# Decode attention and its weight loads on one Trainium2 core: compressor loads issued between chunk loads, transposes and sums in another order, value sums in four column groups

**Profile.** The page is one execution under the profiler, slowest core; times in us unless marked ns, Lnnn a source line. Parts: engine busy times, 40 slices in busy tenths (PEclk is TensorE's granted clock), DMA queues, the critical chain, the costliest instruction groups (busy, mean ns, idle before and its releaser), DMA issues. The chain is left out here.

```text
span 2083.0 us, 37313 instructions
## 1 busy us (share of the span) xinstructions
PE 1906.3 (92%) x13931; PEld 1463.1 (70%) x13931; DVE 833.1 (40%) x1950; ACT 684.8 (33%) x1500; POOL 104.4 (5%) x250
## 2 busy tenths in 40 slices
PE   5999978898889899999999999699999699999898
PEld 3776436444677655566777777499997499999776
DVE  2000225447343376653444444411114645544554
ACT  2011100024112376653444444311114345454433
POOL 0000000000000000002111110000000011111000
PEclk7999989999998699999999999799999699999999
DMA  8544110265631200015666664312223122322222
GB/s 289 176 162 163 41 42 11 75 200 193 204 142 44 78 13 2 1 56 186 184 187 187 196 192 132 102 61 81 81 82 116 41 82 81 100 81 81 91 95 82
DMA packets 189417, 229.76 MB, mean 110 GB/s; under 512 B 21639, under 2 KB 142412, under 8 KB 189011
## 3 DMA queue, kind: packets, MB, share of 16 engines
q1 hardware_dynamic: 180350, 198.92, 29.7%
q0 software_dynamic: 8960, 29.37, 4.5%
HBM read 212.72 MB, written 23.85 MB: 114 GB/s over the span
## 5 line engine op out<-in xcount | busy, mean ns | idle before, releaser
L218 PE MATMUL ps<-h_high,up_split_weights 128*128 128x272 f32 x1408 | 236.2, 290 | 6.5 <-DVE h_low L206 6.5
L218 PEld LDWEIGHTS ps<-h_high,up_split_weights 128*128 128x128 f32 x1408 | 200.1, 190 | 6.6 <-issue 6.6
L1607 PE MATMUL ps<-dc_segments_fm,cmp_w_sb 64*128 64x128 f32 x2048 | 147.1, 283 | 0.1
L218 PE MATMUL ps<-h_low,up_split_weights 128*128 128x272 f32 x704 | 146.1, 289 | 0.0
L1607 PEld LDWEIGHTS ps<-dc_segments_fm,cmp_w_sb 64*128 64x128 f32 x2048 | 124.7, 187 | 20.9 <-issue 20.9
L2529 PE MATMUL ps<-ffn_out_split_weights,ffn_out_split_lhs 128*128 128x512 f32 x528 | 125.9, 398 | 1.5 <-DVE ffn_out_split_lhs L2603 1.5
L617 PE MATMUL ps<-h_fm,weights 128*128 128x272 f32 x512 | 124.2, 402 | 1.6 <-ACTq L672 1.6
L1727 POOL DMA_DIRECT2D weights<-in_cache_cmp_kv x112 | 60.4, 539 | 1191.6 <-issue 1191.6
L617 PEld LDWEIGHTS ps<-h_fm,weights 128*128 128x128 f32 x512 | 98.0, 194 | 30.9 <-issue 7.6
L2529 PEld LDWEIGHTS ps<-ffn_out_split_weights,ffn_out_split_lhs 128*128 128x128 f32 x528 | 99.9, 191 | 25.0 <-issue 2.7
L218 PEld LDWEIGHTS ps<-h_low,up_split_weights 128*128 128x128 f32 x704 | 111.6, 190 | 0.0
(11 more groups left out here) (476 smaller groups left out, 3232.9 us busy)
## 6 DMA issues: line engine op xcount, KB each, us to landing
slc_pages<-in_cache_slc_kv SPq DMA_DIRECT2D x256, 128.0 KB, 2.2
weights<-in_cache_cmp_kv POOLq DMA_DIRECT2D x112, 256.0 KB, 3.6
weights<-in_w_in SPq DMA_DIRECT2D x13, 2048.0 KB, 8.4
weights<-in_w_up SPq DMA_DIRECT2D x44, 512.0 KB, 4.8
ada_rest_weights<-in_w_ada SPq DMA_DIRECT2D x16, 1024.0 KB, 7.4
mlstm_fm_then_residual<-in_state_C SPq DMA_DIRECT2D x8, 1024.0 KB, 6.3
out_s_C<-c_new SPq DMA_DIRECT2D x8, 1024.0 KB, 8.7
win_rows<-in_cache_win_kv SPq DMA_DIRECT2D x16, 512.0 KB, 3.6
```

The lines of the kernel that those rows point to most:

```text
L218: last = pe.matmul(out(half), a[:, k, c0:c0 + P], b[:, k, half * HALF:(half + 1) * HALF], start=k == 0 and n == 0, stop=k == KT - 1 and n ...
L1607: last = pe.matmul(out[:, :, self.wide * h:self.wide * (h + 1)], s.w1[AD * o:AD * (o + 1), kv, at].rearrange("p a e -> p (a e)"), self.xt[ ...
```

**Timings so far.**

- median of three runs: 2080.47 us
- profiled execution, own time: 2084.62 us
- its span: 2083.0 us
- mean granted TensorE clock: 0.938 of full
- TensorE matmul busy: 1906.3 us (92%)
- TensorE weight load busy: 1463.1 us (70%)
- VectorE busy: 833.1 us (40%)
- ScalarE busy: 684.8 us (33%)
- GpSimd busy: 104.4 us (5%)

**Computes.**

```python
def nsa_sample(q, gates, qpos, kv_cmp, kv_slc, kv_win, past_kv, cmp_w1, cmp_pe, cmp_w2):
    ...
    out = nsa_block(q, gates, qpos, compress(full_cmp, cmp_w1, cmp_pe, cmp_w2), to_blocks(full_slc), win, win_pos)

def compress(kv, w1, pe, w2):
    ...
    first = jnp.einsum('bnskgd,ksde->bnkge', seg[:, :-1], w1[:, :CMP_STRIDE])
    second = jnp.einsum('bnskgd,ksde->bnkge', seg[:, 1:], w1[:, CMP_STRIDE:])
    hid = jax.nn.gelu(first + second + pe_bias[:, None, :])
    return jnp.einsum('bnkge,kef->bnkgf', hid, w2)

def nsa_block(...):
    p_c = masked_softmax(jnp.einsum('bqgrd,bjgd->bgrqj', qg, cmp_kv[:, :, 0]), ...)
    o_c = jnp.einsum('bgrqj,bjgd->bqgrd', p_c, cmp_kv[:, :, 1])
    imp = jnp.einsum('bgrqj,js->bgqs', p_c, coverage(n_cmp, n_slc))
    ...                                    # the 16 best blocks of 64 rows
    p_s = masked_softmax(s_s, mask_s)      # selected rows
    o_s = jnp.einsum('bgrqkl,bgqkld->bqgrd', p_s, sel[..., 1, :])
    p_w = masked_softmax(...)              # window of 512 rows
    o_w = jnp.einsum('bgrqw,bwgd->bqgrd', p_w, win_kv[:, :, 1])
    o = g[..., 0:1] * o_c + g[..., 1:2] * o_s + g[..., 2:3] * o_w
```

**Modification.** The ten compressor loads (`w1`, `pe_rows`, `w2`) are issued three, three and four at a time ahead of chunks 2, 3 and 4. In decode attention groups of transposes and groups of compressor sums come two in a row, scores stand after the sums, and the copies of ScalarE and VectorE are put in the matching order. The value sums alternate between partitions 0 to 63 (even terms) and 64 to 127 (odd terms), and the last transpose is multiplied by two stacked identities (`fold`), which adds the halves.

```diff
@@ -1302,14 +1302,17 @@
             sp.dma_start(rope[:], a["rope"]).then_inc(small_in, 16)
             sp.dma_start(a["s_win"][0, :, 0:WIN - NT].rearrange("b w x g d -> b w (x g d)"),
                          a["cache_win_kv"][0, :, NT:WIN].rearrange("b w x g d -> b w (x g d)")).then_inc(s.new_stored, 16)
-            for odd in range(2):
-                for kv in range(2):
-                    for half in range(2):
-                        sp.dma_start(s.w1[AD * odd:AD * (odd + 1), kv, :, half, :],
-                                     a["cmp_w1"][0, kv, STRIDE * half:STRIDE * (half + 1)].rearrange("s d e -> d s e")).then_inc(s.small_in, 16)
-            sp.dma_start(s.pe_rows[:], a["cmp_pe"][0].rearrange("x s d -> (x s) d")).then_inc(s.small_in, 16)
-            sp.dma_start(s.w2[:], a["cmp_w2"][0].rearrange("x e f -> e x f")).then_inc(s.small_in, 16)
+            def load_compress(first, end):
+                for n in range(first, end):
+                    odd, kv, half = n // 4, n // 2 % 2, n % 2
+                    sp.dma_start(s.w1[AD * odd:AD * (odd + 1), kv, :, half, :],
+                                 a["cmp_w1"][0, kv, STRIDE * half:STRIDE * (half + 1)].rearrange("s d e -> d s e")).then_inc(s.small_in, 16)
+
             for c in range(2, CHUNKS):
+                load_compress(3 * (c - 2), min(3 * (c - 1), 8))
+                if c == CHUNKS - 1:
+                    sp.dma_start(s.pe_rows[:], a["cmp_pe"][0].rearrange("x s d -> (x s) d")).then_inc(s.small_in, 16)
+                    sp.dma_start(s.w2[:], a["cmp_w2"][0].rearrange("x e f -> e x f")).then_inc(s.small_in, 16)
                 sp.wait_ge(w_split, PIECES * (c - 1))
                 ring.load(sp, c % 2, matrix(w_in, O_AQ + 512 * c), after=(raw_used, c - 1))
             for n, name in enumerate(names):
@@ -1952,7 +1955,8 @@
         imp = sb("importance", [QR, 2, NBLK + 1])
         top = sb("top8", [QR, 8])
         at_wait = sb("at_wait", [QR, 4])
-        o_tm = sb("output_rows", [QR, 2 * AD])
+        o_tm = sb("output_rows", [2 * QR, 2 * AD])
+        fold = sb("fold_rows", [2 * QR, QR])
         largest = sb("chunk_max", [QR, 5])
         nmax = sb("minus_max_dec", [QR, 3])
         sums = sb("sums_dec", [QR, 3])
@@ -2071,11 +2075,11 @@
                 last.then_inc(small_scored, 1)
 
                 turn_keys(0)
+                turn_keys(1)
                 turn_pages(0, 0)
-                turn_keys(1)
                 turn_pages(0, 1)
+                score(0)
                 turn_pages(0, 2)
-                score(0)
                 turn_pages(0, 3)
                 pe.wait_ge(c_prob, b + 1)
                 for k in range(2):
@@ -2083,30 +2087,33 @@
                 last.then_inc(c_turned, 1)
 
                 turn_pages(1, 0)
+                turn_pages(1, 1)
                 mix(0, 0)
-                turn_pages(1, 1)
                 mix(0, 1)
                 pe.wait_ge(c_copied, b + 1)
                 pe.matmul(s.ps[0:QR, 5, 320:320 + NBLK + 1], pcT[:, 0, :], cover[:], start=True, stop=True).then_inc(imp_done, 1)
                 turn_pages(1, 2)
-                mix(0, 2)
+                turn_pages(1, 3)
                 turn_keys(2)
+                turn_keys(3)
                 pe.wait_ge(imp_copied, b + 1)
                 pe.matmul(s.ps[:, 5, 360:360 + NBLK + 1], same_gt[:], imp[:, 0, :], start=True, stop=True).then_inc(imp_done, 1)
-                turn_pages(1, 3)
+                mix(0, 2)
                 mix(0, 3)
-                turn_keys(3)
-                for q in range(4):
-                    turn_pages(2, q)
-                    score(q + 1)
-                    if q < 3:
-                        turn_keys(2 * q + 4)
-                    mix(1, q)
-                    if q < 3:
-                        turn_keys(2 * q + 5)
-                for q in range(4):
-                    turn_pages(3, q)
-                    mix(2, q)
+                score(1)
+                for c in range(2, CHUNKS):
+                    u, q = 2 + (c - 2) // 2, 2 * ((c - 2) % 2)
+                    turn_pages(u, q)
+                    turn_pages(u, q + 1)
+                    turn_keys(2 * c)
+                    turn_keys(2 * c + 1)
+                    mix(u - 1, q)
+                    mix(u - 1, q + 1)
+                    score(c)
+                turn_pages(3, 2)
+                turn_pages(3, 3)
+                mix(2, 2)
+                mix(2, 3)
                 turn_probabilities(0)
                 mix(3, 0)
                 mix(3, 1)
@@ -2122,14 +2129,14 @@
                     + [(pT[0:DEC, 20 + n, :], s.kv_dec[:, 512 * (1 + n) + 256:512 * (2 + n)]) for n in range(2)]
                 for n, (lhs, rhs) in enumerate(terms):
                     for p in range(2):
-                        q = slice(PAIR * p, PAIR * (p + 1))
-                        last = pe.matmul(s.ps[q, 7, 0:P], lhs[:, q], rhs[:, P * p:P * (p + 1)], start=n == 0, stop=n == len(terms) - 1)
+                        q, out = slice(PAIR * p, PAIR * (p + 1)), QR * (n % 2) + PAIR * p
+                        last = pe.matmul(s.ps[out:out + PAIR, 7, 0:P], lhs[:, q], rhs[:, P * p:P * (p + 1)], start=n < 2, stop=n >= len(terms) - 2)
                 last.then_inc(weighed, 1)
 
                 if more:
                     comp.tensor_second(pe, b + 1)
                 pe.wait_ge(o_copied, b + 1)
-                turn(s.ps[:, 0, 0:QR], o_tm[:], True).then_inc(o_turned, 1)
+                pe.matmul(s.ps[:, 0, 0:QR], o_tm[:], fold[:], start=True, stop=True).then_inc(o_turned, 1)
 
             comp.tensor_first(pe, source, lambda h: pe.wait_ge(cmp_in[h], HALF_IN))
             comp.tensor_second(pe)
@@ -2156,8 +2163,8 @@
                 move(0)
                 act.wait_ge(c_max, b + 1)
                 act.activation(sc[:, 0, :], s.ps[0:QR, 5, 0:NCMP], ACT.Exp, bias=nmax[:, 0:1], accum_out=sums[:, 0:1]).then_inc(c_exp, 1)
+                move(1)
                 move_pages(0, 0)
-                move(1)
                 move_pages(0, 2)
                 move_pages(1, 0)
                 act.wait_ge(w_max, b + 1)
@@ -2168,15 +2175,15 @@
                 move_pages(2, 0)
                 move(4)
                 move(5)
+                move_pages(2, 2)
                 move(6)
                 move(7)
-                move_pages(2, 2)
+                move_pages(3, 0)
                 move(8)
                 move(9)
-                move_pages(3, 0)
+                move_pages(3, 2)
                 act.wait_ge(s_max, b + 1)
                 act.activation(ss[:], ss[:], ACT.Exp, bias=nmax[:, 1:2], accum_out=sums[:, 1:2]).then_inc(s_exp, 1)
-                move_pages(3, 2)
                 act.wait_ge(p_turned, b * 3 + 1)
                 act.copy(pT[:, 16:20, :], s.ps[:, 6, 0:4 * QR].rearrange("p (a n) -> p a n", a=4))
                 act.copy(pT[0:DEC, 21, :], s.ps[0:DEC, 6, 4 * QR:5 * QR]).then_inc(p_moved, 1)
@@ -2202,7 +2209,10 @@
         def _(dve):
             link = Chain(dve, step)
             dve.sem_inc(comp.moved_odd, 1)
-            link(dve.memset(qb[:], 0.0))
+            dve.memset(qb[:], 0.0)
+            for n in range(2):
+                last = dve.tensor_copy(fold[QR * n:QR * (n + 1), :], s.ident[QR * n:QR * (n + 1), QR * n:QR * (n + 1)])
+            link(last)
             STEPS = 16
 
             def set_queries(b):
@@ -2272,21 +2282,21 @@
                 add_mask(0)
                 move_pages(2, 1)
                 add_mask(1)
+                move_pages(2, 3)
                 add_mask(2)
-                move_pages(2, 3)
+                move_pages(3, 1)
                 link(add_mask(3))
                 dve.tensor_reduce(nmax[:, 1:2], largest[:], X, ALU.max, negate=True).then_inc(s_max, 1)
                 if more:
                     set_queries(b + 1)
-                move_pages(3, 1)
+                move_pages(3, 3)
                 scale(1, ss, s_exp, s_scaled)
-                move_pages(3, 3)
                 if more:
                     for kv in range(2):
                         comp.vector_add(dve, b + 1, kv)
 
                 dve.wait_ge(weighed, b + 1)
-                dve.tensor_copy(o_tm[:], s.ps[0:QR, 7, 0:P]).then_inc(o_copied, 1)
+                dve.tensor_copy(o_tm[:], s.ps[:, 7, 0:P]).then_inc(o_copied, 1)
                 if more:
                     comp.vector_second(dve, kc[:], vc[:], b + 1).then_inc(packed, 1)
                 dve.wait_ge(o_turned, b + 1)
```

**Outcome.** Change in run time: -1.1%.

The changed kernel takes 2062.1 us (median of 9 runs, 2055.95 to 2071.53) against 2083.68 us for the kernel before on the same chips (9 runs): ratio 0.9894, 95% interval 0.9871 to 0.9917. It is 22 us faster. The forecast of 2041 us stood 40 us under the 2080.47 us known then, and its upper end was 2059 us.

The account below looks back on a forecast made before the run. TensorE, busy for 92% of the span, was taken to bound the kernel in both changed places. Savings of 17 us (input projection), 20 us (seven sequences) and 3 us (the last) made 40 us, so 2041 us, range 2024 to 2059.

Parts of the forecast that it names:

- The value sums: Decode attention: 92 instructions fall from 5.34 to 2.8 us in four column groups, saving 2.6 us in each of eight sequences.
- the new order: Decode attention: half of the transpose-to-sum changes go, at about 0.28 us each, and the score waits go: 2.9 us per sequence.
- the input projection: Third weight chunk issued near 537 us behind three small loads at 6.4 us each, landing well before 564: 17 us saved.
- a later last score: Decode attention: the last score comes later before the selected probabilities, giving back about 1 us per sequence.
- the wait for the keys: Decode attention: TensorE will wait about 2 us for the next sequence's keys, as their loads start after the last keys turn.
- That stretch: Decode attention, from the last keys turned to the next sequence's keys wanted: shortened by some 4.5 us.
- The 2.8: Decode attention: net saving of about 2.8 us per sequence, in seven sequences, after waiting for keys.
- Decode attention as a whole: Decode attention: 20 us saved over seven sequences and 3 us in the last.

**Why the prediction was wrong.**

The direction was right and the size was not: 2041 us with a range to 2059 was forecast, 2062.1 us measured. The main cause of the measured gain is the new order of transposes, compressor sums and scores: with it undone and all else kept, the kernel takes 2081.07 us, 19 us more than the changed one and 0.9991 of the kernel before. By the profiles the loads, issued between the weight chunks, bring about 5 us; value sums in four column groups bring nothing while the key loads are late. Of the 40 us forecast 18 are missing: by the profiles 12 in the input projection and 4 in decode attention.

The input projection was to save 17 us and saved 5.1; this step of the forecast failed. It took the eight compressor loads' 51.2 us of issue, divided by eight, and gave each 6.4 us, so that with three ahead of it the third weight chunk would be issued at 537 us. But the time wasn't spread over them. This line of the trace of the kernel before, which was there to be read, gives the shortest, middle and longest of the eight issues in ns:

```profile
L1308 SPq DMA_DIRECT2D cmp_w_sb<-in_cmp_w x8: 702/1590/37317, 517.3 to 567.0; - x8
```

One issue took 37.3 us and half of them 1.6 us or less. SyncE had issued an 8 MB copy of the window cache into its output just ahead of them. After the change three loads took 43.4 us, the chunk was issued at 559.4 us, and TensorE waited 9.14 us instead of 15.76. Of these 6.6 us 1.5 were lost again, as from the third chunk's first decode rows to the fourth's TensorE took 27.0 us instead of 25.6 (24.2 without the wait). With the copy moved behind the chunk loads, three loads took 5.2 us, the chunk was issued at 531 us, the wait fell to 0.30 us and the kernel to 2050.47 us, 11.6 us less. That is the missing part: from the first to the last decode rows the projection takes 114.7 us before, 109.6 after and 98.0 with the copy moved, so the 17 us were there to be had, and the copy was what held the chunk.

The value sums (probability times value) were to take 2.8 us per sequence in four column groups instead of 5.3, and take 2.95. This was right as the price of the sums, and it is no part of the measured gain: with two groups again the kernel takes 2055.34 us, ratio 0.9825 (0.9788 to 0.9861) against 0.9894 (0.9871 to 0.9917) for the changed one. Per pass, by the profiles of the two, the four groups save 2.4 us in the sums; the wait for keys grows by (18.7 - 5.1)/7 = 1.9 us, 0.4 us go to a wait for the compressor's gelu that the longer sums had hidden, which leaves 0.1 us. But the pass is 0.6 us longer, and that goes with the granted clock, which is 0.93 of full over the six passes in the middle where it is 0.97 with two groups. Where no key is late the four groups do pay: with the old order and early key loads they take the pass from 49.4 to 48.1 us.

The new order was to save 2.9 us per pass and cost 1 us by a later last score, 1.9 us net. It saves more: with the key loads issued early a pass takes 44.9 us with the new order and 48.1 with the old, 3.2 us; with late key loads and two column groups it falls from 49.8 to 47.2. Half of the changes from transposes to sums, and no wait of a score for ScalarE's copies, make the middle of the pass denser: two groups of page transposes, two of keys, two of sums and a score take 1066.35 - 1061.49 = 4.86 us, start to start of the scores:

```profile
1061.49 1.05 PE L2051 MATMUL ps<-k_turned,q_blocks 128*32 128x512 f32 x4
1062.47 1.09 PE L1594 MATMUL ps<-ident_sb,weights 128*128 128x128 f32 x8
1063.40 1.04 PE L2042 MATMUL ps<-ident_sb,slc_pages 128*128 128x128 f32 x8
1064.37 2.06 PE L1610 MATMUL ps<-dc_segments_fm,cmp_w_sb 64*128 64x128 f32 x32
1066.35 1.05 PE L2051 MATMUL ps<-k_turned,q_blocks 128*32 128x512 f32 x4
```

In the kernel before the same groups stood in two places and took 4.07 + 1.68 = 5.75 us. With late keys the difference counts in two places. With the old order and all else as changed, the part of a pass from the first to the last key transposes, where no key load binds, takes 28.0 us, with the new one 26.2; about 1 us of this is a longer stretch at half clock. The rest of the pass takes 23.8 us against 21.6, as the last key loads land 4.2 us after their last issue instead of 2.0; why they do wasn't tried alone. The value sums lie behind the last key transposes, in the part that the key loads bind. The cost of the later score was there too, and smaller: TensorE waits 0.57 us per pass for the selected probabilities, not 1.

The forecast named the wait for the keys, and its mechanism was right: 17 loads of about 1.1 us each start when the last keys are turned, and need longer than the stretch that the change has shortened. That stretch shrank by 4.5 us, as forecast (23.5 us before, 21.6 less the wait of 2.6 after). The wait was mis-sized, 2 us against 2.67 in each of seven passes: the loads were taken to land 1.3 us after their last issue ends, and TensorE starts 2.0 us after it. A pass in the middle saved 1.94 us where 2.8 was forecast. The 2.8 holds a slip too, as the forecast's own 4.5 less 2 is 2.5; then 0.67 us go to the longer wait and 0.26 to what else went with it (early key loads save 2.93 us, not 2.67), and TensorE's own saving was 4.87 us instead of 4.5. Decode attention as a whole saved 18.9 us instead of 23. With the key loads issued early the changed kernel takes 2038.73 us, 23 us less, while the same edit leaves the kernel before at 0.9988: it is the change that makes the keys late.

The forecast took decode attention at full clock. In the changed kernel the granted clock is 0.50 to 0.53 in the four microseconds after each of the seven key waits, and back at 1.00 within 4.5 us in six of them (behind the last it stays at 0.50 for 10 us). But it has fallen ahead of the wait (window, PE busy, clock, DMA share, GB/s; the wait is the second line):

```profile
1092.73:1093.16 0.43, 0.43 (x12) 0.50 0.03 10
1093.16:1095.80 2.64, 0.01 (x1) 0.50 0.51 148
1095.80:1099.80 4.00, 4.00 (x18) 0.53 0.64 209
1099.80:1103.80 4.00, 4.00 (x37) 1.00 0.38 119
```

The first four transpose groups of a pass take 3.6 us there where four take 1.9 us later in the same pass. The Trainium skill, "TensorE: Matmul & The Clock Gate", section "HAM oscillation — how this bites in real kernels", tells of a kernel in which each wait for a DMA is followed by multiplications at half clock. That half clock stands behind each key wait agrees (0.53 behind the one of 2.64 us); that the wait brings it doesn't fit these rows, as TensorE was busy when the clock fell (its last eight small scores ahead of the wait took 0.43 us, 0.29 at full clock). With early keys and no such wait the first four microseconds of a pass still show 0.69. So the stretch at half clock is longer with the wait (about 6.8 us against 3.4), but most of the added length is the wait itself, and taking the wait away gave back only 0.26 us beyond it.

**What to carry over.**

Before a gain is counted on every engine's own rows, compare the stretch that gets shorter with the transfers that must fit in it; here the stretch shrank by 4.5 us, some 2 us of which were slack, and the rest became a wait. Where a loop has a part that a transfer binds and one that it doesn't, a saving is only sure to be kept in the second. When a queue's issue time is to be divided among its entries, ask for the shortest, middle and longest first: one issue of 37 us behind a large copy looks like eight of 6.4. Issue large copies that nobody waits for behind the loads that somebody does, and free buffers piece by piece, so that loads start when their own piece is read.

**What was not expected of the hardware.**

- A short wait was followed by a long stretch at half clock: with the old order and four column groups TensorE waited 1.6 us for the keys, the clock fell within that wait, and it was 0.50 for 6 us behind it (1097.4 to 1103.4 us). Together, wait and clock cost more than the sums had saved, and a pass took 51.5 us instead of 49.8.
- In the changed kernel the clock fell while TensorE was busy, ahead of the wait that seemed to bring it: 0.50 from 1092.73 us, wait from 1093.16.
- The start of a pass ran at a lower clock than full even without any wait for keys. With early keys it did so in all six passes of the middle with the new order (0.69 in one of them) and in four of six with the old (0.73 in one); in the kernel before, with two column groups, in three of six: a pass at full clock took 49.0 us and one with the lower clock 50.3 (51.0 the first, which has a key wait of 0.8 us too). Why the clock falls there without a wait wasn't tested.
- A copy of 8 MB from memory to memory held up small loads behind it in the same queue for some 37 us, while the mean share of the DMA engines was 0.71 in the first 13 us and 0.48 to 0.56 from 530 to 560 us: an engine share well below one doesn't mean that a queue is free. Whether the loads would have gone at once from another queue wasn't tried.
